# RWKV-7 keys in a two-layer decoder trunk: head squares on VectorE, and another order of the work up to the values

**Profiler page.** One profiled execution on the slowest core, in us unless ns is written; L12 is line 12 of the kernel. 1 busy time (PEld: TensorE's weight loads), 2 busy tenths in 40 slices (PEclk: granted clock), 3 DMA queues, 4 the chain that ended last, 5 costly groups with the idle time before them and its releaser, 6 DMA issues.

```text
span 1206.7 us, 18317 instructions
## 1 busy us (share of the span) xinstructions
PE 1122.8 (93%) x6994; PEld 892.5 (74%) x6994; DVE 891.8 (74%) x1222; ACT 557.5 (46%) x802; POOL 33.3 (3%) x40
## 2 busy tenths in 40 slices
PE   5899999989799999999999999798999878999998
PEld 2678888777467788887778888576676866888886
DVE  3789888789978888886898887887693468554453
ACT  3345434555855444436454344567343325444331
POOL 2000000000000000000000000000003300000000
PEclk8999999989889999998999999898999989999999
DMA  9878898376227888985779988421542223744640
GB/s 336 285 282 298 297 322 302 117 258 162 70 70 250 305 297 296 316 314 174 266 261 309 321 294 290 127 87 36 176 134 47 74 71 122 245 166 166 208 174 36
DMA packets 186677, 252.24 MB, mean 209 GB/s; under 512 B 30513, under 2 KB 122673, under 8 KB 186609
## 3 DMA queue, kind: packets, MB, share of 16 engines
q1 hardware_dynamic: 182386, 250.79, 61.4%
q10 hardware_dynamic: 4224, 0.52, 0.3%
HBM read 249.19 MB, written 2.10 MB: 208 GB/s over the span
## 4 chain that ended last, share of the span: by engine, by line
PE 73%; DVE 17%; ACT 4%; issue 3%; DMA 1%; SPq 0%; POOL 0%; DVEq 0%; ACTq 0%; POOLq 0%
PE bank L793 21%; PE bank L795 20%; PE bank L794 20%; DVE ada_acc L2111 3%; DVE gu_lo L2183 3%; ACT gu_hi L1566 2%; PE bank L859 1%; DVE dn_lo L2193 1%; DMA front<-in_ada_w_dram 1%; PE bank L1083 1%; DVE probs L2721 1%; DVE gu_lo L2267 1%; PE bank L802 1%; PE bank L768 1%; PE bank L1163 1%
## 5 line engine op out<-in xcount | busy, mean ns | idle before, releaser
L793 PE MATMUL bank<-gu_hi,xT_hi 128*128 128x512 f32 (+1 forms) x944 | 378.1, 401 | 18.0 <-DVE xT_lo L2232 6.1
L795 PE MATMUL bank<-gu_hi,xT_lo 128*128 128x512 f32 (+1 forms) x944 | 371.8, 394 | 0.0
L794 PE MATMUL bank<-gu_lo,xT_hi 128*128 128x512 f32 (+1 forms) x944 | 370.8, 393 | 0.0
L2183 DVE TENSOR_TENSOR gu_lo<-raw,gu_hi 128x2048 fp32r<-128x2048 f32 (+1 forms) x106 | 235.7, 2257 | 17.1 <-ACT gu_hi L1566 16.7
L793 PEld LDWEIGHTS bank<-gu_hi,xT_hi 128*128 128x128 f32 x944 | 180.7, 191 | 62.5 <-issue 8.3
L795 PEld LDWEIGHTS bank<-gu_hi,xT_lo 128*128 128x128 f32 x944 | 180.8, 192 | 38.9
L794 PEld LDWEIGHTS bank<-gu_lo,xT_hi 128*128 128x128 f32 x944 | 181.0, 192 | 37.1 <-issue 0.7
L1566 ACT CAST gu_hi<-raw 128x2048 fp32r<-128x2048 f32 (+1 forms) x108 | 200.2, 1883 | 10.9 <-DMA raw<-in_ffn_w_gu_dram 8.0
L2111 DVE SCALAR_TENSOR_TENSOR ada_acc<-ada_raw,cact,ada_acc 128x512 f32<-128x512 f32 x224 | 168.3, 752 | 10.1
L1584 ACT ACTIVATE hid<-bank 128x256 f32<-128x256 f32 x88 | 33.6, 382 | 221.0 <-PE bank L795 221.0
L793 PE MATMUL bank<-dn_hi,hT_hi 128*128 128x512 f32 x320 | 131.3, 410 | 1.8 <-DVE dn_lo L2193 1.8
(11 more groups left out here) (293 smaller groups left out, 1136.2 us busy)
## 6 DMA issues: line engine op xcount, KB each, us to landing
raw<-in_ffn_w_gu_dram SPq DMA_DIRECT2D x176, 512.0 KB, 8.5
ada_raw<-in_ada_w_dram SPq DMA_DIRECT2D x128, 512.0 KB, 7.1
raw<-in_ffn_w_down_dram SPq DMA_DIRECT2D x40, 1024.0 KB, 4.9
raw<-in_rwkv_w_rkv_dram SPq DMA_DIRECT2D x24, 512.0 KB, 4.7
raw<-in_dsa_w_in_dram SPq DMA_DIRECT2D x16, 512.0 KB, 5.0
front<-in_ada_w_dram SPq DMA_DIRECT2D x12, 512.0 KB, 10.0
last_raw<-in_ffn_w_down_dram SPq DMA_DIRECT2D x4, 1024.0 KB, 8.8
raw<-in_dsa_w_out_dram SPq DMA_DIRECT2D x8, 512.0 KB, 4.7
```

Of the source, the lines that this page charges most:

```text
L793: nc.tensor.matmul(out_ap, sta_hi, mov_hi, start=start, stop=False, skip_group_check=True)
L794: nc.tensor.matmul(out_ap, sta_hi, mov_lo, start=False, stop=False, skip_group_check=True)
L795: return nc.tensor.matmul(out_ap, sta_lo, mov_hi, start=False, stop=stop, skip_group_check=True)
L2183: nc.vector.tensor_tensor(gu_lo[:, par, ks, 0:width], buf[:, i, 0:4 * width].rearrange("p (k c) -> p k c", k=4), gu_hi[:, par, ks, 0:width ...
```

**Old kernel.**

| what | value |
|---|---|
| time, median of 3 runs | 1206.31 us (1206.02 to 1207.86) |
| profiled execution, its own time | 1208.43 us |
| span of the profiled execution | 1206.7 us |
| PE busy | 1122.8 us (93%) |
| DVE busy | 891.8 us (74%) |
| ACT busy | 557.5 us (46%) |
| mean granted TensorE clock | 0.964 |

**Task.**

```python
r, k, v = jnp.einsum('nbsd,nde->nbse', xrkv, w_rkv)
a = jax.nn.sigmoid(a0 + (xa @ a1) @ a2)
g = jax.nn.sigmoid(xg @ g1) @ g2
kk = (k * k_k).astype(f32).reshape(B, S, H, N)
kk = kk / jnp.maximum(jnp.sqrt(jnp.sum(kk * kk, axis=-1, keepdims=True)), 1e-12)
k = k * (1 + (a - 1) * k_a)
bh = kk * ah
```

**Patch.** The squares of the scaled keys are made by one DVE multiply over both tiles into a new buffer `kk_sq` and one DVE sum by head, instead of 16 ACT instructions with accumulators for each half; `kk_sq` lies where `wa2` was, so that DVE waits for `wa_out` ahead of it. PE turns the first half of the keys ahead of the second part of the second key product, not behind it, and the wait for `kd(0)` (which reads the banks that take the turned `k_tok` of the second half) now stands only ahead of those. ACT loads the table of the root ahead of the second half's root, and rounds the first half of `mix_v` ahead of copying the second key block out. DVE norms the first half ahead of the gain, rounds the rests of the values ahead of the second half's keys, and makes `ab(1)` ahead of the mask of `ba(0)`.

```diff
--- before.py
+++ after.py
@@ -174,7 +174,7 @@
         mixes = [mix_k, mix_v, mix_r]
         hid_wa = place("hid_wa", [P, TT, P + CH], at=r0 + 16 * K1)
         hid_g = place("hid_g", [P, 2, TT, P + CH], at=r0 + 16 * K1)
-        kk_junk = place("kk_junk", [P, 8, HD], BF16, at=r0 + 19 * K1)
+        kk_sq = place("kk_sq", [P, TT, HALF], at=dn_at + 16 * K1)
         sigT = place("sigT", [P, KD // 2, NB_L, 2, BL], at=dn_at + 32 * K1)
         aT = place("aT", [P, KD // 2, NB_L, 2, BL], at=dn_at + 40 * K1)
         keep = place("keep", [P, KD * SEQ], at=dn_at + 48 * K1)
@@ -1127,6 +1127,8 @@
                     pe.wait_ge(proj_out, 2 * d + 2)
                     pe.wait_ge(kk_normed, 2 * d + 2)
                     for dst, src in zip(into, (kk_toks[d], k_toks[d])):
+                        if d and src is k_toks[d]:
+                            pe.wait_ge(kd_ready, 1)
                         for t in range(TT):
                             for j in range(4):
                                 mm = nc.tensor.transpose(of_place(dst[t], j), src[:, t, j * P:(j + 1) * P], plain)
@@ -1216,13 +1218,12 @@
                         mm = nc.tensor.matmul(G[i][0:c1 - c0, 0:SEQ], g1[:, k, c0:c1], mix_g[:, k, :],
                                               start=k == 0, stop=k == KD - 1)
                     mm.then_inc(lora_ready, 1)
-                project(K_BLOCK + 1, 1, TB)
                 pe.wait_ge(wa_out, 2 * KD)
                 turn_k(0)
+                project(K_BLOCK + 1, 1, TB)
                 ba(0)
                 pe.wait_ge(wa_hid_ready, 4)
                 project(V_BLOCK, 0, G)
-                pe.wait_ge(kd_ready, 1)
                 turn_k(1)
                 project(V_BLOCK, 1, G, range(0, 1))
                 ba(1)
@@ -1814,20 +1815,9 @@
                             "p (n c) -> p n c", c=BL),
                                              ACT.Sigmoid, bias=cols[:, e, m:m + 1]).then_inc(wa_out, 1)
 
-                def kk_squares(d):
-
-                    for t in range(TT):
-                        act.wait_ge(kk_made, 2 * d + t + 1)
-                        if d or t:
-                            act.wait_ge(kk_squared, 16 * d + 8 * t)
-                        for hh in range(8):
-                            n = 32 + 16 * d + 8 * t + hh
-                            nc.scalar.activation(kk_junk[:, hh, :], kk_toks[d][:, t, hh * HD:(hh + 1) * HD], ACT.Square,
-                                                 accum_out=rstat[:, n:n + 1]).then_inc(kk_squared, 1)
-
                 def kk_roots(d):
 
-                    act.wait_ge(kk_squared, 16 * d + 16)
+                    act.wait_ge(kk_squared, d + 1)
                     r = rstat[:, 32 + 16 * d:48 + 16 * d]
                     nc.scalar.activation(r, r, ACT.Sqrt).then_inc(root_ready, 1)
 
@@ -1862,15 +1852,15 @@
                 act.wait_ge(decay_out, 1)
                 nc.scalar.activation(cum[:], cum[:], ACT.Exp, scale=DECAY).then_inc(decay_out, 1)
                 nc.scalar.activation(decay_before[:], decay_before[:], ACT.Exp, scale=-DECAY).then_inc(decay_out, 1)
+                kk_roots(0)
                 round_half(V_BLOCK, 0)
-                kk_squares(0)
-                kk_roots(0)
                 round_half(V_BLOCK, 1)
                 lora_hidden(2, hid_g[:, 0], G[0][:, 0:SEQ], ACT.Sigmoid)
                 lora_hidden(3, hid_g[0:GL - P, 1], G[1][0:GL - P, 0:SEQ], ACT.Sigmoid)
+                root_table()
+                round_mix(MIX_V, range(0, 1))
                 projected(K_BLOCK + 1, TB, lambda t: k_toks[1][:, t, :])
-                round_mix(MIX_V)
-                kk_squares(1)
+                round_mix(MIX_V, range(1, 2))
                 kk_roots(1)
                 round_half(V_BLOCK + 1, 0)
                 round_half(V_BLOCK + 1, 1)
@@ -2309,6 +2299,13 @@
                         nc.vector.tensor_tensor(kk_toks[d][:, t, :], k_toks[d][:, t, :], kk_row[:, d * HALF:(d + 1) * HALF],
                                                 ALU.mult).then_inc(kk_made, 1)
 
+                def kk_squares(d):
+
+                    chain(nc.vector.tensor_tensor(kk_sq[:], kk_toks[d][:], kk_toks[d][:], ALU.mult))
+                    nc.vector.tensor_reduce(rstat[:, 32 + 16 * d:48 + 16 * d],
+                                            kk_sq[:].rearrange("p t (h c) -> p (t h) c", c=HD), AX.X, ALU.add
+                                            ).then_inc(kk_squared, 1)
+
                 def kk_norm(d):
 
                     r = rstat[:, 32 + 16 * d:48 + 16 * d]
@@ -2390,36 +2387,41 @@
                 mix_in(2, mix_v)
                 dve.wait_ge(ln_in, 16)
                 kk_scaled(0)
+                dve.wait_ge(wa_out, 2 * KD)
+                dve.wait_ge(kk_made, 2)
+                kk_squares(0)
                 mix_in(0, mix_r)
+                kk_norm(0)
                 dve.wait_ge(decay_out, 1)
                 for o in range(2):
                     nc.vector.tensor_copy(chunk_decay[:, o], decay_in[:, :, :, o, BL - 1])
-                dve.wait_ge(wa_out, 2 * KD)
                 dve.wait_ge(mix_ready, 4)
                 for k in range(KD):
                     ins = nc.vector.tensor_scalar(of_pair(gain, k), of_pair(aT, k), cols[:, 3, k:k + 1], cols[:, 5, k:k + 1],
                                                   ALU.mult, ALU.add)
                 chain(ins)
                 dve.wait_ge(decay_out, 2)
-                kk_norm(0)
                 chain(nc.vector.tensor_tensor(aT[:], aT[:], cum[:], ALU.mult))
                 chain(nc.vector.tensor_tensor(gain[:], gain[:], cum[:], ALU.mult))
                 dve.wait_ge(decay_out, 3)
                 ab(0)
+                rest_half(V_BLOCK, 0)
+                rest_of_mix(MIX_V, range(0, 1))
                 kk_scaled(1)
-                rest_half(V_BLOCK, 0)
-                rest_of_mix(MIX_V)
+                dve.wait_ge(kk_made, 4)
+                kk_squares(1)
                 kd(0)
+                rest_of_mix(MIX_V, range(1, 2))
                 kk_norm(1)
+                rest_half(V_BLOCK, 1)
+                ab(1)
                 dve.wait_ge(masks_made, 13)
                 ba_masked(0)
-                rest_half(V_BLOCK, 1)
-                ab(1)
+                rest_half(V_BLOCK + 1, 0)
                 kd(1)
-                rest_half(V_BLOCK + 1, 0)
+                ba_masked(1)
                 chain(nc.vector.memset(inv_out[:], 0.0))
                 chain(nc.vector.memset(inv_out[:].rearrange("p s u -> p (s u)")[:, 0:CH * CH:CH + 1], 1.0))
-                ba_masked(1)
                 rest_half(V_BLOCK + 1, 1)
                 rest_half(R_BLOCK, 0)
                 rest_of_mix(MIX_R, range(0, 1))
```

**Forecast.** The prediction took VectorE and TensorE in turn to set the stretch up to the values. An earlier split of `mix_r`, about 3 to 4.5 us, was carried to the end: 1206.3 - 3.9 = 1202.4 us, between 1200.3 and 1205.2 us.

**After the run.** Change in run time: -0.26%.

Both kernels were timed in 20 executions each: 1208.66 us before (1204.89 to 1212.99) and 1206.07 us after (1202.39 to 1210.08). The ratio is 0.9974, with a 95% interval of 0.9964 to 0.9984: the changed kernel is faster by about 3.1 us (1.9 to 4.4 us); the two medians stand 2.6 us apart, inside that interval.

The account below looks back on a forecast made before the run.

Parts of the forecast that it names:

- value product: PE's first product with the value weights: forecast to start near 833.3 us instead of 837.15 us.
- split of `mix_r`: VectorE's work just ahead of the inverse: forecast to come about 3 to 4.5 us forward from 869.05 us.
- first root: ScalarE's root for the first key half: forecast near 818 us instead of 823.7, removing VectorE's idle 5.88 us.
- second `ab`: VectorE's `ab` of the second half: forecast to start near 843.0 us instead of 846.15 us, 3.1 us earlier.
- two gains: At VectorE's second `ab`: the 1.80 us wait on PE turns into work, and the mask moved behind pays the rest.
- rival of a slower kernel: VectorE's added 4.9 us falls on the path, PE waits at fallen clock; 1207.5 us; chance of slower 0.06.
- the level: The whole kernel's time before the change, taken as 1206.3 us, from which the forecast subtracted 3.9 us.
- the shift should reach the end: Behind the inverse on VectorE nothing is taken away, so the kernel's end moves too: 1206.3 - 3.9 = 1202.4 us.

**Why the path held and the stated range did not.**

All times in a trace are counted here from one point ahead of the change, the start of `mix_v` on VectorE. The value product is PE's first product with the value weights, and the split of `mix_r` is VectorE's last work ahead of the inverse.

- The main cause of the gain is that VectorE's wait for ScalarE's root is gone, and that the first value half no longer waits behind the work that replaced it. Before, VectorE stood idle 5.88 us while ScalarE squared sixteen heads one by one and took their root, and PE waited 3.93 us behind it. With squares and sums on VectorE (1.23 + 1.22 us a half) and the rests of the values ahead of the second keys, the value product started 3.92 us earlier and the first split of `mix_r`, behind which the inverse begins, 4.5 us earlier. The whole change took 0.9974 times the time before (0.9964 to 0.9984), about 3.1 us less.
- Neither part does it alone. With the squares alone on VectorE that split stayed in place (61.49 instead of 61.50 us; ratio 0.9991, 0.9977 to 1.0006). With the new order alone it came at 61.75 us and the ratio was 1.0014 (1.0001 to 1.0026). With the squares and only the value rests moved ahead it came at 58.75 us; the ratio, 0.9989 (0.9976 to 1.0002), doesn't show that gain clear of the scatter. There PE still waited 1.50 us for a rest of the values behind the mask, 0.17 us with the whole change; the mask alone was not run. The whole change brought 57.00 us, and without PE's earlier turn 57.51 us at a ratio of 0.9974, so PE's order adds next to nothing.
- About the clock. Before, the granted clock was 0.50 after PE's idle stretch, and 14 of the value product's 24 matmuls took 0.43 us instead of 0.23 us. With the change the product ran at full clock, 5.7 us instead of 8.4 us. PE's turn of the second keys right behind it came 5.1 us earlier (32.86 instead of 37.96 us). A product of 8.4 us from the new start at 25.68 us would have ended near 34.0 us, 3.9 us earlier (an estimate from these numbers): the earlier start carries most of the 5.1 us, the clock about 1.2 us.
- When the gap of the old kernel was filled with products of ones, all its waits for ScalarE kept, the value product took 5.6 us instead of 8.4 us, the split of `mix_r` came 2.75 us earlier and the kernel took 0.9983 times its time (0.9968 to 0.9997). The 2.8 us of the value product are the clock's. How much of the 2.1 us in the time is the clock's stays open, as two idle stretches of PE within the head products, 1.19 and 1.97 us, vanished too. The Trainium skill ("TensorE: Matmul & The Clock Gate", Part 1: The HAM clock gate) puts it as "the default state is throttled, and activity releases the throttle"; this run agrees, with granted 1.00 instead of 0.50 and 0.61 in the value product.
- The steps that held: the first root was forecast 5.7 us earlier than before and came 5.9 us earlier; the value product was forecast 3.85 us earlier and came 3.92 us earlier; the second `ab` (the decays on the second keys) was forecast 3.1 us earlier and came 3.77 us earlier; the split of `mix_r` was forecast 3 to 4.5 us earlier and came 4.5 us earlier in one trace and 2.8 us earlier in another. For the second `ab` the prediction let two gains, PE's wait of 1.80 us and the mask of 1.41 us moved behind it, pay for the added squares. They pay 3.2 us for 2.45 us, and with the first `ab` 3.07 us earlier that makes the measured 3.8 us. The rival of a slower kernel, VectorE without slack under 4.9 us of added work, did not come: PE waited 1.44 us ahead of the second turn, at full clock.
- The step that failed first was the level, the first term of the sum 1206.3 - 3.9 = 1202.4 us. It took 3.9 us from a median of three executions, 1206.31 us. Twenty executions of the same kernel gave 1208.66 us, with 1204.89 to 1212.99 us between the extremes; the profiled one, 1208.43 us, had already stood 2.1 us above the three. The measured 1206.07 us lies 0.87 us above the range's end of 1205.2 us for this reason; as a ratio the forecast was 0.9968, inside the interval. A range that rests on three executions has to hold the level's own scatter as well as the change's.
- The second step, "the shift should reach the end", is not shown to hold. The timing gives 3.1 us, with 1.9 to 4.4 us possible, against a shift of 4.5 us in one trace and 2.8 us in the other; it can't tell a loss on the way from the scatter of the stretch itself. The traces show what can eat the shift. In the second one a later value product ran in part at half clock. Farther on, the products of `of_head` and `v_tok`, the same instructions as before, took 12.3 us in the first trace and 10.6 us in the second instead of 9.1 us, at a granted clock of 0.58 and 0.68 instead of 0.81. Behind them the lead over the trace before was 1.3 and 1.2 us. Without PE's earlier turn they took 9.1 us and the lead stayed 4.0 us, so it isn't a fixed price of the change. Whether such a fall is likelier once the stretch ahead runs fast stays open: it was 9.1 us in five traces, three of them with the value product in part slow, and longer in three (the change twice, the filled gap once).

**What to carry to other kernels.**

When work moves to another engine, ask what stands behind it in that engine's list: the squares alone won nothing that could be measured, because those of the second half stood ahead of what PE waited for, and one reordering freed 2.75 us of the stretch. Count an idle stretch of PE twice, once for the wait and once for the slower matmuls behind it, and test it by filling the gap; then look in the trace for what else the filler moved. Lay two traces on each other at a point ahead of the change before a span is compared, and base a forecast of 0.3% on the ratio and not on the level of three executions.

**What the runs showed of the hardware.**

- Sixteen ScalarE squares of 64 elements with an accumulator took 4.1 us (818.06 to 822.19 us, 0.24 us for one), the same work on VectorE as one multiply and one sum by head 2.45 us. The Trainium skill ("VectorE: DVE Perf Modes", The TRN2 errata) says that operations of ScalarE and VectorE that read SBUF pay a fixed extra cost per instruction; that sixteen small ones cost more than two large ones agrees with it, though no run here parts this cost from that of the accumulator or of the other engine.
- Adding 6.9 us of PE work that computes nothing made the old kernel 2.1 us faster (ratio 0.9983, 0.9968 to 0.9997). The value product behind it ran at a granted clock of 1.00, where it had 0.50 and then 0.61.
- In the changed kernel's second trace PE fell to half clock behind an idle stretch of 2.36 us and that piece of the value product slowed; in its first trace 2.07 us at the same place left the clock full.
- The clock also fell with PE busy all the time: in the products of `of_head` and `v_tok` it was 0.81 before, and 0.58 in the first trace of the change, behind 5 us of full clock and no idle time.
- Same instructions, other times: from the mask of `pair_br` to the end of the span, where no list was changed in any kernel, eight traces took from 275.55 us (the kernel before) to 280.04 us (the changed kernel, second trace). A gain of 3 us can't be read from two spans alone. The first trace after, from `mix_v` to its end, is even longer than before's, 400.33 against 399.15 us, though the stretch in question is 4.5 us shorter.
